# Output projection of an encoder layer in three float32r passes with split operands

### Which function is being tuned?

```python
merged = (jax.nn.sigmoid(gate_a) * (attn @ w_attn_up[i])
          + jax.nn.sigmoid(gate_s) * (ssm @ w_ssm_up[i]))
h = h + merged @ w_out[i]                       # the product that the change is about
h = h + moe(rmsnorm(h, g_ffn[i]), ...)          # router, experts
ple_gate = jax.nn.sigmoid(rmsnorm(h, g_ple[i]) @ w_ple_gate[i])
h = h + ple_gate * (p[i] @ w_ple_proj[i])
```

### What was edited?

Before the projection, ScalarE copies the merged activations of a tile (`m_hi`) and each chunk of the weight (`wo_hi`) to float32r, and VectorE subtracts these from the originals (`m_lo`, and `wo_lo`, which is written over `wout`). Each float32 product becomes three float32r products: high by high, high by low, low by high. The weight is split once, chunk by chunk, ahead of tile 0; the activations are split tile by tile, two tiles ahead, in a buffer of two. TensorE waits for each chunk's split in tile 0, and for the tile's split in each tile.

```diff
--- before.py
+++ after.py
@@ -80,11 +80,19 @@
 MAX_STEPS = tuple(range(3, 3 + NT)) + (NT + 3,)
 WOUT_PARTS = ((0, 2), (2, 4), (4, NC))
 GATE_SPLITS = 2 * NC
+TAIL_SPLITS = GATE_SPLITS + NC + NT
 
 
 def block_of(e):
 
     return (TEAM + 1) * (e // TEAM) + 1 + e % TEAM
+
+
+def out_split(i=None, c=None):
+
+    if c is not None:
+        return GATE_SPLITS + 2 + c
+    return GATE_SPLITS + (1 if i == 0 else NC + 1 + i)
 
 
 def split_no(f=None, c=None):
@@ -245,6 +253,12 @@
         sb("wh1_at", [P, 2 * NC * P])
         wh = [split_over("wh0", "wh0_at", [P, 2 * NC, P]), split_over("wh1", "wh1_at", [P, 2 * NC, P])]
         wl = [split_over("wl0", "wm0", [P, 2 * NC, P]), split_over("wl1", "wm1", [P, 2 * NC, P])]
+        wo_hi = [nc.alloc_sbuf_tensor_at("wo_hi0", [P, 5, D], F32R, offset=at["wm0"]),
+                 nc.alloc_sbuf_tensor_at("wo_hi1", [P, 3, D], F32R, offset=at["wh0_at"])]
+        wo_hi = [wo_hi[c // 5][:, c % 5, :] for c in range(NC)]
+        wo_lo = split_over("wo_lo", "wout", [P, NC, D])
+        m_hi = split_over("m_hi", "qk", [P, 2, NC, P])
+        m_lo = nc.alloc_sbuf_tensor_at("m_lo", [P, 2, NC, P], F32R, offset=at["qk"] + 2 * D * mybir.dt.size(F32))
         free_to(base)
 
 
@@ -682,6 +696,19 @@
                     weights_hi(n // 2 + 1)
 
             act.wait_ge(S("mrg_taken"), 2 * NC)
+
+            def merged_hi(i):
+
+                if i >= 2:
+                    act.wait_ge(S("wo_ready"), i - 1)
+                f(m_hi[:, i % 2], mergedT[:, :, P * i:P * i + P], ACT.Copy).then_inc(S("split_hi"), 1)
+
+            merged_hi(0)
+            for k, (lo, hi) in enumerate(WOUT_PARTS):
+                act.wait_ge(S(f"ld_out{k}"), 16 if k else 32)
+                for c in range(lo, hi):
+                    f(wo_hi[c], wout[:, c, :], ACT.Copy).then_inc(S("split_hi"), 1)
+            merged_hi(1)
             scratch = sg[:].rearrange("p a b n -> p (a b n)")
             for i in range(NT + 1):
                 if i < NT:
@@ -691,6 +718,8 @@
                     own.wait()
                     f(stat[:, 4, i:i + 1], stat[:, 3, i:i + 1], ACT.Sqrt, scale=1.0 / D, bias=EPS)\
                         .then_inc(S("root2"), 1)
+                    if i + 2 < NT:
+                        merged_hi(i + 2)
                 if i >= 1:
                     for j in range(2):
                         n = 2 * (i - 1) + j
@@ -1178,6 +1207,19 @@
                     weights_lo(n // 2 + 1)
 
             dve.wait_ge(S("ld_out0"), 32)
+
+            def merged_lo(i):
+
+                dve.wait_ge(S("split_hi"), out_split(i=i))
+                v.tensor_tensor(m_lo[:, i % 2], mergedT[:, :, P * i:P * i + P], m_hi[:, i % 2].bitcast(F32),
+                                ALU.subtract).then_inc(S("split_lo"), 1)
+
+            merged_lo(0)
+            for c in range(NC):
+                dve.wait_ge(S("split_hi"), out_split(c=c))
+                v.tensor_tensor(wo_lo[:, c, :], wout[:, c, :], wo_hi[c].bitcast(F32), ALU.subtract)\
+                    .then_inc(S("split_lo"), 1)
+            merged_lo(1)
             for i in range(NT + 1):
                 if i >= 1:
                     k = i - 1
@@ -1197,6 +1239,8 @@
                     dve.wait_ge(S("wo_ready"), i + 1)
                     v.tensor_tensor(h, h, psum[:, b:b + 2, :].rearrange("p k n -> p (k n)"), ALU.add)\
                         .then_inc(S("h1_done"), 1)
+                    if i + 2 < NT:
+                        merged_lo(i + 2)
 
 
             dve.wait_ge(S("sc_done"), 1)
@@ -1479,7 +1523,7 @@
 
 
             for c in range(NC):
-                dve.wait_ge(S("split_hi"), GATE_SPLITS + c + 1)
+                dve.wait_ge(S("split_hi"), TAIL_SPLITS + c + 1)
                 v.scalar_tensor_tensor(out=wpg_lo[:, c, :], in0=wpg[:, c, :], scalar=gplec[:, c:c + 1],
                                        in1=wpg_hi[:, c, :].bitcast(F32), op0=ALU.mult, op1=ALU.subtract)\
                     .then_inc(S("split_lo"), 1)
@@ -1487,7 +1531,7 @@
 
             def evac_h(i):
                 for j in range(2):
-                    dve.wait_ge(S("split_hi"), GATE_SPLITS + NC + 2 * i + j + 1)
+                    dve.wait_ge(S("split_hi"), TAIL_SPLITS + NC + 2 * i + j + 1)
                     v.tensor_tensor(hp_lo[:, i % 2, 4 * j:4 * j + 4, :],
                                     psum[:, j, :].rearrange("p (c t) -> p c t", c=4),
                                     hp_hi[:, i % 2, 4 * j:4 * j + 4, :].bitcast(F32), ALU.subtract)\
@@ -1780,13 +1824,16 @@
                 if i < NT:
                     if i >= 2:
                         pe.wait_ge(S("h1_done"), i - 1)
+                    pe.wait_ge(S("split_lo"), out_split(i=i))
                     for c in range(NC):
-                        for k, (lo, hi) in enumerate(WOUT_PARTS):
-                            if i == 0 and c == lo:
-                                pe.wait_ge(S(f"ld_out{k}"), 16 if k else 32)
+                        if i == 0:
+                            pe.wait_ge(S("split_lo"), out_split(c=c))
                         for nh in range(2):
-                            ins = mm(psum[:, 2 * (i % 2) + nh, :], mergedT[:, c, P * i:P * i + P],
-                                     wout[:, c, HALF * nh:HALF * nh + HALF], start=(c == 0), stop=(c == NC - 1))
+                            o = psum[:, 2 * (i % 2) + nh, :]
+                            cols = slice(HALF * nh, HALF * nh + HALF)
+                            mm(o, m_hi[:, i % 2, c, :], wo_hi[c][:, cols], start=(c == 0), stop=False)
+                            mm(o, m_hi[:, i % 2, c, :], wo_lo[:, c, cols], start=False, stop=False)
+                            ins = mm(o, m_lo[:, i % 2, c, :], wo_hi[c][:, cols], start=False, stop=(c == NC - 1))
                     ins.then_inc(S("wo_ready"), 1)
                 if 1 <= i <= NT:
                     pe.wait_ge(S("hn_done"), i)
@@ -1963,7 +2010,7 @@
                     pe.wait_ge(S("h2_summed"), i + 1)
                     for j in range(2):
                         if i >= 1:
-                            pe.wait_ge(S("split_lo"), GATE_SPLITS + NC + 2 * (i - 1) + j + 1)
+                            pe.wait_ge(S("split_lo"), TAIL_SPLITS + NC + 2 * (i - 1) + j + 1)
                         for c in range(4):
                             at = P * (4 * j + c)
                             ins = tr(psum[:, j, P * c:P * c + P], h2t[i % 4][:, at:at + P], ident)
@@ -1973,10 +2020,10 @@
                         pe.wait_ge(S("prj_taken"), i - 1)
                     project_p(i - 1, 2)
                 if i == NT - 1:
-                    pe.wait_ge(S("split_lo"), GATE_SPLITS + NC + 2 * i + 2)
+                    pe.wait_ge(S("split_lo"), TAIL_SPLITS + NC + 2 * i + 2)
                     project_p(i, 0)
                 if i < NT:
-                    pe.wait_ge(S("split_lo"), GATE_SPLITS + NC + 2 * i + 2)
+                    pe.wait_ge(S("split_lo"), TAIL_SPLITS + NC + 2 * i + 2)
                     if i >= 2:
                         pe.wait_ge(S("pg_done"), i - 1)
                     for nh in range(2):
```

### What did one profiled run look like?

How to read it: one execution, slowest core, us unless ns; L and a number is a source line. 1 busy time by engine, 2 the same in 40 slices (tenths; PEclk the granted TensorE clock), 3 DMA queues, 4 the chain that set the end, 5 groups by cost and what they waited for, 6 DMA issues and landing times.

```text
span 1750.7 us, 19037 instructions
## 1 busy us (share of the span) xinstructions
PE 1609.8 (92%) x7330; PEld 1046.1 (60%) x7330; DVE 791.5 (45%) x1314; ACT 407.1 (23%) x722; POOL 240.3 (14%) x337
## 2 busy tenths in 40 slices
PE   6999878999999999989979879999999999963997
PEld 5776753444447677654544447677676776732665
DVE  6559575666651111111138732322322332235885
ACT  3111052333341110101120112222222222231443
POOL 0000010000000000000000022222222232226540
PEclk9989578999999999999989899999999999986999
DMA  6591000000020100022243179999999999668871
GB/s 238 229 398 69 1 0 1 1 0 34 1 82 33 66 33 34 33 96 108 96 176 137 60 278 369 406 382 355 370 370 362 373 356 367 250 259 294 286 282 48
DMA packets 72025, 321.02 MB, mean 183 GB/s; under 512 B 12608, under 2 KB 14976, under 8 KB 61312
## 3 DMA queue, kind: packets, MB, share of 16 engines
q1 hardware_dynamic: 31344, 180.32, 26.8%
q0 software_dynamic: 33408, 110.13, 16.7%
q10 hardware_dynamic: 7184, 29.36, 4.2%
HBM read 241.09 MB, written 89.13 MB: 189 GB/s over the span
## 4 chain that ended last, share of the span: by engine, by line
PE 66%; issue 15%; DMA 9%; DVE 7%; POOL 1%; ACT 1%; SPq 0%; POOLq 0%; DVEq 0%; ACTq 0%
PE psum L1888 13%; PE psum L1906 7%; PE psum L1788 6%; PE psum L1713 6%; PE psum L1751 5%; DMA y_rows<-lp 5%; PE psum L1875 3%; PE psum L1765 3%; PE psum L1767 3%; PE psum L1766 3%; PE psum L1825 3%; PE psum L1699 2%; PE psum L1729 2%; PE psum L1730 2%; DVE h2pre L1505 1%
## 5 line engine op out<-in xcount | busy, mean ns | idle before, releaser
L1888 PE MATMUL psum<-wexp,xgT 128*32 128x256 f32 (+1 forms) x2176 | 295.9, 385 | 9.3 <-DMA wexp<-in_w_exp 9.3
L1888 PEld LDWEIGHTS psum<-wexp,xgT 128*32 128x32 f32 (+1 forms) x2176 | 229.4, 149 | 87.5 <-issue 40.9
L559 ACT ACTIVATE lp<-psum 128x512 f32<-128x512 f32 (+1 forms) x164 | 70.7, 438 | 373.4 <-PE psum L1888 198.5
L1906 PE MATMUL psum<-wexp,lp 128*32 128x512 f32 (+1 forms) x544 | 156.8, 609 | 0.0
L1713 PE MATMUL psum<-pexp,vaug 128*128 128x512 f32 x256 | 132.3, 598 | 0.0
L1788 PE MATMUL psum<-wout,mergedT 128*128 128x512 f32 x256 | 112.8, 600 | 5.1 <-DMA wout<-in_w_out 5.1
L559 ACT ACTIVATE pexp<-psum 128x512 f32<-128x512 f32 x128 | 76.4, 597 | 157.7 <-PE psum L1730 157.7
L833 DVE TENSOR_TENSOR sg<-sg,psum 128x512 f32<-128x512 f32 x32 | 20.6, 684 | 201.5 <-ACT sg L559 201.5
L1455 DVE COPY lp<-psum 128x512 f32<-128x512 f32 x82 | 56.4, 688 | 111.0 <-DMA y_rows<-lp 93.9
L1127 DVE TENSOR_REDUCE smax<-psum 128x1 f32<-128x1024 f32 x64 | 78.0, 1224 | 61.9 <-PE psum L1699 61.9
L1765 PE MATMUL psum<-xh,wh 128*128 128x512 f32 x256 | 105.9, 414 | 0.0
(11 more groups left out here) (288 smaller groups left out, 2407.1 us busy)
## 6 DMA issues: line engine op xcount, KB each, us to landing
wexp<-in_w_exp SPq DMA_DIRECT2D x72, 1536.0 KB, 10.6
y_rows<-lp POOLq DMA_DIRECT2D x82, 512.0 KB, 10.1
y_rows<-const ACTq DMA_DIRECT2D x1, 28672.0 KB, 77.9
wm<-in_w_merge SPq DMA_DIRECT2D x8, 1408.0 KB, 6.0
htile<-in_x SPq DMA_DIRECT2D x8, 512.0 KB, 3.6
h_rows<-htile SPq DMA_DIRECT2D x8, 512.0 KB, 2.6
hn_rows<-hntile SPq DMA_DIRECT2D x8, 512.0 KB, 2.6
wpg<-in_w_ple_gate SPq DMA_DIRECT2D x16, 256.0 KB, 11.3
```

What stands on the lines that cost most here:

```text
L559: return nc.scalar.activation(out_, in_, func, **kw)
L1888: ins = mm(psum[own_rows, 2 + b, 0:2 * F], xgT[:, b, c, own_rows], wexp[:, slot, 2 * F * c:2 * F * c + 2 * F], start=(c == 0), stop=(c == ...
L1906: ins = mm(psum[own_rows, 4 + 2 * b + nh, :], hidT[:, b, own_rows], wexp[:, slot, at:at + HALF], start=True, stop=True)
```

### How fast was the old version?

| what | us |
|---|---|
| median of three runs (lowest, highest) | 1752.01 (1749.01, 1754.68) |
| the profiled execution: time, and span of its trace | 1752.64, span 1750.7 |
| TensorE busy in the span | 1609.8 (92%) |
| VectorE, ScalarE busy in the span | 791.5 (45%), 407.1 (23%) |
| output projection L1788: busy TensorE, from 771.3 to about 897 | 112.8 |
| `wout`'s three loads issued from 766.2 to 767.1; issue to landing, least, median, most | 5.0, 7.1, 11.7 |

### What did the forecast say?

The prediction took TensorE to bound the projection and summed 1752.0 - 19.8 (seven tiles) - 0.5 (tile 0) = 1731.7 us. It forecast 1732 us, with 1727 to 1739 us holding it 8 times in 10.

### Faster or slower?

The edit saved 0.97% of the run time.

| kernel | median us | lowest, highest | runs |
|---|---|---|---|
| before, beside the change | 1756.21 | 1749.01, 1758.96 | 7 |
| after | 1734.85 | 1732.88, 1743.93 | 7 |

The ratio after to before is 0.9903, 95% interval 0.9876 to 0.9929, so the kernel became faster by about 17 us (0.97% of 1752.01), with 12 to 22 us inside the interval; the medians of the table are 21.4 us apart. The traces of the two profiled executions are 1750.7 and 1731.1 us long, 19.6 us apart. Two of the seven runs after were near 1743.9 us and the other five at 1732.9 to 1736.3 us; no trace of the longer ones was kept, so their cause stays open (their mean granted clocks were 0.940 and 0.938, against 0.940 to 0.944 in the others). They and the spread of the runs before, 10 us, make the interval wide.

What follows compares the result with a forecast made beforehand.

Steps and rivals of the forecast that it cites:

- TensorE bounds the stage, without a gap once the weight has landed: Output projection: TensorE is the bound and works without a gap once the weight has landed, 13.79 us a middle tile.
- The price of a pass, 0.228 us: Projection: each float32r product costs 0.228 us, read from the gates stage, so a tile's 48 cost 10.96 instead of 13.79 us.
- The predicted gain of seven tiles, 19.8 us: Projection, the seven tiles after tile 0: each saves 2.83 us, together 19.8 us.
- The splits per tile are hidden: Later tiles: ScalarE and VectorE get about 1.0 and 1.2 us more each, hidden because splitting runs two tiles ahead.
- Tile 0, forecast 0.5 us shorter: Projection's first tile: it waits for splits and ends near 786.1 us, where it ended at 786.6 before, saving 0.5 us.
- Their landing: Start of the projection: the last part of the weight lands near 778.8 us (767.1 + 11.7).
- these four chunks would go at VectorE's pace: Tile 0, after ScalarE's 1.04 us copy of chunk 4: VectorE needs 1.22 us for each chunk, TensorE 1.4 for the last.
- A lower clock after the broken start could cost 1 to 4 us: Start of the projection: a lower TensorE clock after the broken start could take back 1 to 4 us; not in the sum.
- The total: Whole kernel: 1752.0 - 19.8 - 0.5 = 1731.7 us, predicted as 1732 us, with 0.94 chance of being faster.

### Why the prediction held in the main, and where it missed

The stage meant here runs from the issue of the load of the projection's weight to VectorE's addition of the last tile, tile 7. The main cause of the measured outcome is the lower price of the product on TensorE, which bounds tiles 1 to 7 of this stage. A tile of the projection fell from 13.79 to 10.99 us. Tiles 1 to 7 together took 110.29 us and take 90.63 us, 19.66 us less, where the two profiled executions differ by 19.6 us. With all the splits kept and only the float32 products put back, the gain was gone (1756.08 against 1755.71 us, ratio 1.0007, interval 0.9991 to 1.0024).

- **TensorE bounds the stage, without a gap once the weight has landed: right for tiles 1 to 7.** With one of the three float32r products (passes) that replace a float32 product left out, a late tile took 9.96 us instead of 13.59, so each of the 16 passes taken away came back in full, 0.227 us. Under the change TensorE was busy for all of 62 us of middle tiles, at a granted clock of 1.00.
- **The price of a pass, 0.228 us, read from the merge stage of the kernel before: right.** It was 0.229 us in the projection (10.99 us over 48 passes). The predicted gain of seven tiles, 19.8 us, was measured as 19.66. The Trainium skill, page "FP8 and Floating Point Precision", section TensorE Precision Notes, says that true FP32 takes four passes through the array. The trace fits that in number: 13.79 us over 16 products is 0.862 us a product, and as four passes that is 0.215 us each. An estimate from that page's count, three passes for four, takes a tile to three quarters of 13.79 us, 10.3 us; measured is 10.99 us, 0.80 of 13.79, as a float32r pass here takes 0.229 and not 0.215 us.
- **The splits per tile are hidden: right.** VectorE's and ScalarE's additional work per tile is 1.23 and 1.05 us, and when both splits were made twice for tiles 2 to 7 the stage took 111.58 instead of 111.49 us.
- **Tile 0, forecast 0.5 us shorter: wrong in sign.** It ended 20.79 us after the issue of the weight's load, where it had ended after 20.66, so 0.13 us longer. The weight is split in eight chunks, and the last four, chunks 4 to 7, land together. Their landing was predicted well: ScalarE took chunk 4 up 12.56 us after the issue, and 12.6 was assumed. The step that failed was that these four chunks would go at VectorE's pace, 1.22 us a chunk, with TensorE 1.4 us behind the last. VectorE did four chunks in 4.63 us, 1.16 us each, but TensorE needs six passes a chunk, 6 x 0.228 = 1.37 us. So it was TensorE that paced them: VectorE had ended the last chunk at 785.4 us, and TensorE ended the tile only at about 787.9 us. Four times 1.37 us behind chunk 4, ready at 781.1 us by the prediction's own figures, would have given 786.5 instead of 786.1 us. The trace has 5.98 us from chunk 4 ready, at about 781.94 us, to VectorE's addition at 787.92: 0.12 until TensorE's first pass, 5.59 for its 24 passes, and 0.27 until the addition, where 5.06 us had been forecast. With one pass of three left out TensorE needs only 0.91 us a chunk, VectorE binds, and tile 0 ended 1.0 us earlier. Tile 0 kept nothing of the 2.8 us that each later tile saves, because it now waits for the weight's last part and its splits; with the float32 products put back behind the splits, TensorE started 2.6 us later after the load's issue, and tile 0 ended 2.84 us later.
- **A lower clock after the broken start could cost 1 to 4 us: it came, and cost at most 0.1 us.** After 7.4 us without work, TensorE's first passes were 0.43 us apart, for about 4 us, at a granted clock of 0.59 and then 0.73 in windows of 5 us. But the first four chunks had time, as the last part of the weight had not yet landed and been split. TensorE began chunk 4 at 782.06 us, right behind chunk 3, and VectorE had it ready at about 781.9 us. The prediction's sum had no term for the clock; that this came out so, and only just, is luck. In the kernel before, such a stretch (a clock of 0.68 from 771 to 776 us) lay on the path: tile 0 took 15.4 us of TensorE there and a later tile 13.79. The Trainium skill, page "TensorE: Matmul & The Clock Gate", section "Wait — 56ns, not 53.3ns?", gives 426.7 ns between passes of 512 columns at the 1.2 GHz level; the 0.43 us of the trace agrees.
- **The total.** The prediction took 20.3 us off 1752.0; the two traces differ by 19.6 us, the medians by 21.4, and the ratio of all runs says 17.0 us with 12 to 22 us in its interval. The measured median of 1734.85 us lies in the stated range of 1727 to 1739, 3.1 us above the sum; the stage accounts for 0.8 us of that (19.53 us saved, 20.3 forecast). What separates 17, 19.6 and 21.4 us isn't settled: it is the size of the scatter between runs. One of six or two of seven executions of the changed kernel were 9 to 13 us above the median, and fifteen of the kernel before ran from 1750.98 to 1764.49 us.

### What carries over to other kernels?

Where TensorE is the bound and float32 products fill it, three float32r passes over split operands cost 0.80 of one product, if the two engines that split have room: here they needed 1.05 and 1.23 us a tile beside 13.59 us from one tile to the next. Read the price of a pass from a stage of the same kernel that already works so, and check how far the operand that is split once (the weight) hides behind its load: here the first tile gained nothing, and the splits ahead of it alone delayed TensorE by 2.5 us. In a pipelined start work out each engine's time per chunk and let the largest set the pace, rather than the one that comes last in the chain.

### What did the runs show of the hardware that wasn't expected?

A float32r pass of 128 x 128 by 128 x 512 takes 0.227 to 0.229 us from one to the next at full clock, in three readings: the merge stage before (10.96 us over 48 passes), the projection after (10.99 us over 48), and the difference of one pass (3.63 us over 16). At the lower level of the clock, 1.2 GHz, such passes were 0.43 us apart, 1.9 times as much and not twice. A float32 product of the same shape took 0.862 us in the kernel before (13.79 us over 16).
